# Fixed first experts for each expert stage, router weights loaded a stage earlier, and another order of ranks

### What does this kernel compute?

```python
def moe(h, w_router, b_corr, w_g, w_u, w_d, ws_g, ws_u, ws_d):
    ...
    scores = jax.nn.sigmoid(h @ w_router)            # route()
    sel = scores + b_corr                            # 4 of 8 groups, then the top 8 experts of them
    ...
    # per expert: the tokens that chose it, in blocks
    hid = jax.nn.silu(xb @ w_g[e]) * (xb @ w_u[e])   # 1024 -> 256
    return (hid @ w_d[e]) * wt[:, None]              # 256 -> 1024
    ...
    return shared + routed
```

### What does the change do?

The diff touches four things. `route` no longer loads the router's weights; `mix_out` does, as the first transfer of its own queue, into the table `slot_row` that is free then, with another pairing of rows in the layout. The sort key gets a term (`favour`) that puts experts 0, 1 and 2 first whatever their token counts. The loads of these three therefore need no table: they are issued once the shared expert's weights have landed, the one whose place is the scratch space of the selection (place 3) once the selection is done. `RANKS` of both layers is replaced.

```diff
 RANKS = [
-    [18, 23, 21, 13, 24, 58, 52, 17, 50, 59, 22, 57, 43, 9, 60, 48, 20, 16, 30, 34, 19, 4, 39, 10, 51,
...
+    [0, 1, 2, 30, 14, 58, 48, 40, 44, 27, 21, 22, 23, 59, 57, 37, 18, 12, 43, 26, 20, 60, 41, 42, 11, 46,
...
-    [0, 5, 10, 15, 52, 20, 25, 30, 35, 53, 40, 45, 50, 3, 54, 8, 13, 18, 23, 55, 28, 33, 38, 43, 56, 48,
...
+    [0, 1, 2, 38, 30, 52, 42, 32, 12, 17, 46, 53, 37, 16, 6, 44, 31, 54, 50, 14, 23, 28, 21, 55, 24, 15,
...
+def router_weights(tr):
+    return tr.slot_row[:, :, 0:2 * NE].bitcast(F32)
...
             def _(sp):                                             # in mix_out
+                sp.dma_start(router_weights(tr), tr.dram["w_router"][layer].rearrange("(p q k) e -> p q (k e)", q=QUADS, k=2)) \
+                    .then_inc(router_loaded, 16)
...
             def _(sp):                                             # in route
-                sp.dma_start(wr, dr["w_router"][layer].rearrange("(p k) e -> p k e", k=KD)).then_inc(loaded, 16)
                 sp.dma_start(bias[:], dr["b_router"][layer:layer + 1].to_broadcast([P, NE])).then_inc(loaded, 16)
...
+                sp.wait_ge(s_loaded, 32)
+                for g in range(PRELOADED):
+                    if HOMES[layer][0][g] == SCRATCH:
+                        sp.wait_ge(picked, 1)
+                    load_gate_up(sp, tr, layer, ring, gu_landed[g], g, HOMES[layer][0][g])
+                    load_down(sp, tr, layer, ring, down_landed[g], g, HOMES[layer][0][g])
                 sp.wait_ge(rows_set, 1)
-                for g in range(PRELOADED):
-                    e = sp.value_load(tr.blocks[OWNERS:OWNERS + 1, g:g + 1], min_val=0, max_val=NE - 1)
-                    load_gate_up(sp, tr, layer, ring, gu_landed[g], e, HOMES[layer][0][g])
-                    load_down(sp, tr, layer, ring, down_landed[g], e, HOMES[layer][0][g])
...
-                pe.wait_ge(loaded, 32)
+                pe.wait_ge(router_loaded, 16)
...
-                link(nc.vector.scalar_tensor_tensor(order_key[:], lanes[:], float(NE), iota[:, 0:NE],
-                                                    ALU.mult, ALU.subtract))
+                link(nc.vector.scalar_tensor_tensor(order_key[:], lanes[:], float(NE), favour,
+                                                    ALU.mult, ALU.add))
...
+        favour = T * NE * np.maximum(PRELOADED - np.arange(NE), 0) - np.arange(NE)
```

More of the change, by code:

```diff
@@ L1201, in even_mixer, with mix_out @@
                     gla_outputs(tr, early[:, 0, :], qa, qb, kb, v, sm, gs, cat)
-                mix_out(tr, layer, cat, tile_major(cat), list(range(NT)), w_out[:], out_loaded)
-        feed_forward(tr, layer, cat, list(range(NT)))
+                router_loaded = nc.alloc_semaphore("router_loaded_e")
+                mix_out(tr, layer, cat, tile_major(cat), list(range(NT)), w_out[:], out_loaded, router_loaded)
+        feed_forward(tr, layer, cat, list(range(NT)), router_loaded)
 def mod_vector(tr, layer, i, s):
     return tr.mod_row[layer, i, s:s + 1, :].to_broadcast([P, D])
-def mix_out(tr, layer, cat, vT, tiles, w, w_loaded):
+def router_weights(tr):
+    return tr.slot_row[:, :, 0:2 * NE].bitcast(F32)
+def mix_out(tr, layer, cat, vT, tiles, w, w_loaded, router_loaded):
     nc = tr.nc
@@ L1387, in carve, with route @@
     return parts
-def route(tr, layer, vT, picks, tiles, ring, xg, s_hT, s_sg, gu_landed, down_landed):
+def route(tr, layer, vT, picks, tiles, ring, xg, s_hT, s_sg, gu_landed, down_landed, router_loaded):
     nc, dr = tr.nc, tr.dram
     n_t = len(tiles)
-    HALF, HOTS, SHARED = n_t // 2, 2, 4
+    HALF, HOTS, SHARED, SCRATCH = n_t // 2, 2, 4, 3
     order = load_order(layer)
     with Phase(nc) as ph:
-        wr, sel, m8, lT = carve(ring[:, 3, :], KD * NE, n_t * NE, n_t * NG * 8, HALF * P)
-        wr, sel = wr.rearrange("p (k e) -> p k e", k=KD), sel.rearrange("p (n e) -> p n e", e=NE)
+        sel, m8, lT = carve(ring[:, SCRATCH, :], n_t * NE, n_t * NG * 8, HALF * P)
+        wr, sel = router_weights(tr), sel.rearrange("p (n e) -> p n e", e=NE)
         m8, lT = m8.rearrange("p (n g x) -> p n g x", g=NG, x=8), lT.rearrange("p (n t) -> p n t", t=P)
@@ L1407, in route @@
         before, name = ph.sb("before", [P, P]), ph.sb("name", [P, NT, TOPK])
-        sorting = ph.sb("sorting", [P, 8, NE])
+        sorting = ph.sb("sorting", [P, 9, NE])
         rank_at, wide_of, ready, limit, steady, is_filler, home = (sorting[:, x, :] for x in range(7))
-        own = sorting[:, 7, 0:1]
+        own, favour = sorting[:, 7, 0:1], sorting[:, 8, :]
         quad, row_of = ph.sb("quad", [P, 1]), ph.sb("row_of", [P, 1])
@@ L1454, in route @@
         sorted_ps, codes_ps = by_place[:, 0:2, :], by_place[:, 2, :]
-        loaded, tabled = ph.sem("router_loaded"), ph.sem("tables_loaded")
+        loaded, tabled = ph.sem("bias_loaded"), ph.sem("tables_loaded")
+        ph.adopt([router_loaded])
         by_expert, lT_read, logits, scored = (ph.sem(x) for x in ("by_expert", "logits_read", "logits", "scored"))
@@ L1492, in _ @@
                         lo = tiles[0] + hf * HALF
-                        mm = nc.tensor.matmul(by_e[hf * NE:(hf + 1) * NE, :, :], wr[:, k, :], vT[:, lo:lo + HALF, k, :],
+                        mm = nc.tensor.matmul(by_e[hf * NE:(hf + 1) * NE, :, :], wr[:, k // 2, k % 2 * NE:(k % 2 + 1) * NE], vT[:, lo:lo + HALF, k, :],
                                               start=(k == 0), stop=(k == KD - 1))
@@ L1595, in _ @@
                 nc.vector.tensor_copy(lT, by_e[:]).then_inc(lT_read, 1)
-                dve.wait_ge(loaded, 32)
+                dve.wait_ge(loaded, 16)
                 dve.wait_ge(scored, 1)
@@ L2330, in load_down, with feed_forward @@
         .then_inc(landed, 16)
-def feed_forward(tr, layer, cat, tiles):
+def feed_forward(tr, layer, cat, tiles, router_loaded):
     n_t = len(tiles)
@@ L2346, in feed_forward @@
         s_sg = [ring[:, 4, EXPERT_W - 512 * (i + 1):EXPERT_W - 512 * i] for i in range(2)]
-        route(tr, layer, tile_major(cat), picks, tiles, ring, xg, s_hT, s_sg, gu_landed, down_landed)
+        route(tr, layer, tile_major(cat), picks, tiles, ring, xg, s_hT, s_sg, gu_landed, down_landed, router_loaded)
         experts(tr, layer, cat, ring, xg, picks, tiles, s_hT, s_sg, gu_landed, down_landed)
@@ L2854, in odd_mixer @@
                     w[:], tr.dram["w_out_o"][0].rearrange("(p k) n -> p k n", k=KD)).then_inc(out_loaded, 16))
-            mix_out(tr, layer, cat, tile_major(cat), list(range(CT, NT)), w, out_loaded)
-        feed_forward(tr, layer, cat, list(range(CT, NT)))
+            router_loaded = nc.alloc_semaphore("router_loaded_o")
+            mix_out(tr, layer, cat, tile_major(cat), list(range(CT, NT)), w, out_loaded, router_loaded)
+        feed_forward(tr, layer, cat, list(range(CT, NT)), router_loaded)
 def build(nc, dram, out):
@@ L2921, in _constants @@
         alike = np.tile(np.stack([[r for _, _, r in order], 3 * steady, ready, limit, steady, ~steady, homes])[None], (P, 1, 1))
-        sorting.append(np.concatenate([alike, np.tile(own[:, None, None], (1, 1, NE))], 1))
+        favour = T * NE * np.maximum(PRELOADED - np.arange(NE), 0) - np.arange(NE)
+        sorting.append(np.concatenate([alike, np.tile(own[:, None, None], (1, 1, NE)), np.tile(favour, (P, 1, 1))], 1))
     band = np.stack([np.concatenate([zero, zero, np.where(i >= j, 0.0, NEG), zero, np.where(i <= j, 0.0, NEG)], 1),
```

### What did one profiled run look like?

How to read it: one execution, slowest core, us unless ns; L and a number is a source line. 1 busy time by engine, 2 the same in 40 slices (tenths; PEclk the granted TensorE clock), 3 DMA queues, 4 the chain that set the end, 5 groups by cost and what they waited for, 6 DMA issues and landing times. The chain is left out here.

```text
span 2583.1 us, 42313 instructions
## 1 busy us (share of the span) xinstructions
PE 2308.9 (89%) x14794; PEld 962.7 (37%) x14795; DVE 1081.3 (42%) x2295; ACT 440.8 (17%) x994; POOL 722.2 (28%) x869
## 2 busy tenths in 40 slices
PE   6989887696899999999988799899589999999986
PEld 3554344543532333333323444554233232223222
DVE  3999375633642333333326412332453232332325
ACT  2221254321000000000011311331100000000012
POOL 0111102111244554545430000000135454454420
PEclk8999788898999999999999899999899999999998
DMA  8667001201589999999959310011169999999967
GB/s 302 213 211 261 20 1 49 72 33 64 194 334 405 386 413 412 408 391 381 382 226 391 107 42 0 1 66 41 64 259 365 412 409 380 410 398 386 360 277 303
DMA packets 152357, 634.92 MB, mean 246 GB/s; under 512 B 41628, under 2 KB 48392, under 8 KB 101952
## 3 DMA queue, kind: packets, MB, share of 16 engines
q1 hardware_dynamic: 97984, 496.11, 48.6%
q0 software_dynamic: 48656, 127.52, 13.6%
q10 hardware_dynamic: 5616, 10.04, 1.1%
HBM read 600.50 MB, written 65.13 MB: 258 GB/s over the span
## 5 line engine op out<-in xcount | busy, mean ns | idle before, releaser
L2028 PE MATMUL p_gu<-ring,p_xT 128*32 128x512 f32 (+1 forms) x7040 | 792.9, 603 | 32.2 <-DMA ring<-in_w_exp_up 24.5
L1957 POOL DMA_INDIRECT xg<-rows_x,p_idx x448 | 456.1, 1018 | 200.7 <-issue 106.8
L2028 PEld LDWEIGHTS p_gu<-ring,p_xT 128*32 128x32 f32 x7040 | 220.6, 111 | 520.2 <-issue 509.0
L2044 PE MATMUL p_y<-ring,p_hT 128*32 x3520 | 397.8, 592 | 2.4 <-DVE p_hT L2217 2.4
L2213 DVE TENSOR_TENSOR p_sg<-p_gu,p_sg 128x256 f32<-128x256 f32 x110 | 46.7, 425 | 556.6 <-ACT p_sg L2129 556.6
L2207 DVE STREAM_TRANSPOSE p_xT<-xg 128x1024 f32<-128x1024 f32 x112 | 231.7, 2069 | 13.1 <-DMA xg<-rows_x,p_idx 13.1
L2044 PEld LDWEIGHTS p_y<-ring,p_hT 128*32 128x32 f32 x3520 | 114.3, 110 | 264.7 <-issue 264.7
L2223 DVE COPY p_ys<-p_y 128x512 f32<-128x512 f32 x110 | 76.1, 692 | 294.9 <-PE p_y L2044 289.7
L2129 ACT ACTIVATE p_sg<-p_gu 128x256 f32<-128x256 f32 x110 | 42.1, 383 | 822.5 <-PE p_gu L2028 822.5
L1971 POOL DMA_INDIRECT rows_y<-p_ys,p_y_idx x110 | 113.1, 1028 | 97.0 <-POOL p_y_idx L1968 97.0
L2135 ACT COPY p_ys<-p_y 128x512 f32<-128x512 f32 x110 | 64.4, 585 | 342.7 <-PE p_y L2044 342.7
(11 more groups left out here) (455 smaller groups left out, 2416.3 us busy)
## 6 DMA issues: line engine op xcount, KB each, us to landing
ring<-in_w_exp_gate SPq DMA_DIRECT2D x128, 1024.0 KB, 15.4
ring<-in_w_exp_up SPq DMA_DIRECT2D x128, 1024.0 KB, 20.9
ring<-in_w_exp_down SPq DMA_DIRECT2D x128, 1024.0 KB, 20.2
ring<-rows_y SPq DMA_DIRECT2D x80, 512.0 KB, 10.9
decays<-in_w_mod POOLq DMA_DIRECT2D x24, 1024.0 KB, 6.5
cat_e<-in_w_mod POOLq DMA_DIRECT2D x16, 1024.0 KB, 6.0
p_wmod<-in_w_mod SPq DMA_DIRECT2D x4, 2048.0 KB, 14.0
xg<-rows_x,p_idx POOLq DMA_INDIRECT x448
```

The costliest lines, as they stand in the source:

```text
L1957: nc.gpsimd.indirect_dma_start(out=xg[q][:, part * D // QUADS:(part + 1) * D // QUADS], out_offset=None, in_=tr.rows_x[:, :].rearrange("t ...
L2028: mm = nc.tensor.matmul(gu[q][rows, :], xT[q][:, k, rows], (mine if j else other)[:, :, k, :], start=(k == 0), stop=(k == KD - 1))
L2044: mm = nc.tensor.matmul(yb[half][rows, :], hT[q][:, k, rows], (mine if j else other)[:, k, cols], start=(k == 0), stop=(k == 1))
```

### How long did it take before?

| what | us |
| --- | --- |
| time before, median of three (lowest to highest) | 2609.04 (2602.4 to 2618.84) |
| the profiled execution: its time, its span | 2585.11, 2583.1 |
| TensorE busy / VectorE busy in the span | 2308.9 (89%) / 1081.3 (42%) |
| gate-and-up matmuls of the experts (L2028), idle just before them | 792.9, 32.2 |
| down matmuls of the experts (L2044) | 397.8 |
| expert weights: 384 loads of 1024 KB each, median time to landing | 15.4 to 20.9 |
| HBM read | 600.50 MB |

### Did it help?

Change in run time: -1.1%.

The changed kernel takes 2579.99 us (median of four, 2576.93 to 2583.49) against 2612.18 us of the kernel before (median of four): ratio 0.9893, 95% interval 0.9862 to 0.9923. By this ratio it is about 28 us less; the two medians lie 32 us apart. The profiled execution took 2578.36 us, its span is 2576.4 us.

What follows compares the result with a forecast made beforehand. The prediction took idle TensorE at both routing starts and transfers in layer 1's steps as the limits. Savings of 18 + 9 + 3 = 30 us, and a few more, off 2609 gave 2577 us, between 2555 and 2600.

Steps and rivals of the forecast that it cites:

- Start of the routing: At both routing starts TensorE idles 10.57 and 10.69 us; earlier router weights were to take 9 us off each layer, 18 in all.
- the sentence that everything in the routing hangs on its first matmuls: Claim that all routing work depends on the matmuls awaiting router weights and bias, behind the 18 us expected.
- Early loads of experts 0 to 2: Loading the first three experts earlier was said to buy little by itself; layer 0's old loads landed before the first step.
- Layer 1's steps: A fourth steady expert ahead of the waiting filler was to use idle transfer time at 1900 to 1960 us: 8 to 10 us.
- share 1.00, 402 GB/s: Layer 1's steps were read as bound by transfers, so that only a DMA engine that stood idle could give time back.
- Layer 0's steps: TensorE waits only 5.8 us for weights in this whole stage, so the new order could give some 3 us.
- The way to the other side: Experts 0 to 2 first spoil packing; six more steps of 10.9 us in one layer, about 2656 us; slower by over 1%: 0.07.

### Why the time came out as predicted, and the reasons partly did not

The forecast was 2577 us, from a sum of 30 us and a few more off 2609; measured were 2579.99 us, a ratio of 0.9893. The cause of the gain is twofold. Loading the router's weights a stage earlier, alone, gave a ratio of 0.9965 (0.9934 to 0.9997), about 9 us. The rest comes from the expert steps, and there from the new order of the loads, which shortens TensorE's waits for weights: layer 1's steps went from 607.6 and 608.7 us in two traces of the kernel before to 598.0 and 597.3 us in two traces after (waits 18.8 and 18.0, then 9.9 and 11.1 us), and with that layer's old list put back (experts 0 to 2 still first) to 634.9 us with 40.3 us of waits; the kernel then took 2614.02 us, where the change with its first loads issued late took 2573.01 us on the same chip.

- **Start of the routing, 18 us expected (9 in each layer): mis-sized, and the sentence that everything in the routing hangs on its first matmuls was the wrong step.** The idle time ahead of them did go: the first router matmul comes 8.9 us (layer 0) and 9.0 us (layer 1) sooner after the mixing stage's first transpose. But what hangs on them is the choice of experts; TensorE's own queue holds the shared expert's products next, whose weights are issued some 2 us into the phase and landed 9.0 us after that in the kernel before, 10.0 us in the changed one. TensorE now waits 2.42 and 4.54 us for them, and the rank matmul behind the products runs 21.3 and 20.4 us after the first router matmul, not 19.2 and 14.4. So 2.1 and 6.0 us were given back; 10 us are left of 18. With the rank matmul put ahead of the products it came 18.5 and 14.1 us after the first matmul. That was no gain, since the way from the rank matmul to the first expert step then grew by 11.7 and 9.7 us: in the old kernel the products had been hidden in a stretch where VectorE was choosing. Part of the old idle time could have gone without moving a load: the router's weights had landed 4.6 us after their issue, and the wait ended only with the bias, 8.6 us after its own, which these matmuls do not read. That was not tried.
- **Early loads of experts 0 to 2, nothing expected: no gain shows.** With these loads issued late again the kernel took 2573.01 us, ratio 0.9872, no slower than with early loads (0.9893 and 0.9854 in two runs); an effect of a few us would not show in these intervals.
- **Layer 1's steps, 9 us expected: right in size (about 10 us), wrong in place.** I put the gain into the idle transfer time behind the first steps, where the load queue waits for the choosing of weights. That wait did shrink, from 19.8 to 7.1 us, but the queue then stood for some 27 us before a place that was still in use, and the first 60 us moved less than before, 247 against 277 GB/s. The gain lies further on: in the six windows of 60 us behind, TensorE did 3176 matmuls instead of 3082, at 406 instead of 402 GB/s. My reading of "share 1.00, 402 GB/s" as full rate over 240 us hid a dip: the mean is one of stretches at 410 and one at 378 GB/s, where the changed kernel stays between 408 and 412 GB/s through five windows. That filling this dip is what pays is not shown, since over the first 420 us both kernels moved nearly the same; what is shown is that TensorE waits less for weights, and that the stage's matmuls take it 575.0 and 576.0 us in the two traces after, 579.1 and 578.0 before. Which loads of the new list do it stays open. Nor is fixing the first three experts harmless: with the old list, and the two exchanges of ranks that go with it, it made layer 1's steps 27 us longer than before (634.9 against 607.6), and the new list wins that back and 10 us more.
- **Layer 0's steps, 3 us expected: more.** TensorE's waits for weights there, 5.8 to 7.2 us in three traces with the old list, are 0.2 and 0.3 us in the two after: nearly all of them went, where the forecast took half. The steps take 651.7 and 645.9 us after. Before, two traces with the old list and ordinary times have 659.9 and 659.7 us, the exceptionally quick first one 642.7. Against the ordinary ones the gain is 8 to 14 us, of which 6 to 7 us are those waits; the quick one had as many waits for weights (5.8 us), but 1.2 us instead of 12 us of idle time to which the profile gives no cause. Why was not found. With the lower 8, 10 + 10 + 8 is the measured 28 us.
- **The way to the other side, packing spoiled by the fixed experts: it did not come.** All 58 and 52 steps were kept (TensorE has 5685 and 5096 instructions in them before and after); what the fixing cost with the old list came as waits for weights, not as steps.

The sum was right because errors cancelled, which is luck: 18 us expected and 10 found at the routing, 12 expected and about 18 found in the steps.

### What carries over to other kernels?

When an idle gap is closed by an earlier load, look for the next operand in the same engine's queue: work that had been free inside the gap's shadow may now stand ahead of the critical instruction. Read a stage that is bound by transfers in short windows and by its waits, and not by its mean: a mean share of 1.00 hid a dip, and one wait of the load queue that was shortened by 13 us was followed by another of 27 us. And before a loading order is tuned, trace the kernel twice; here two traces of the same code differ by 17 us in one stage.

### What did the runs show of the hardware?

The plateau of the transfers in layer 1's steps after the change is 408 to 412 GB/s in five windows of 60 us, with expert weights, gathers and stores together. The Trainium skill, page "DMA: Bandwidth & Descriptors", section "Where 436 GB/s comes from", gives 435 GB/s as the ceiling of the fabric and about 358 as the limit of the memory's side, which it says binds loads from there; this trace stays below the first and above the second, and the measurement decides.

In layer 1 the same 16 instructions of shared products took 7.14 us in the kernel before, at a granted clock of 1.00, right behind other matmuls, and 10.05 us after, where TensorE had stood idle for 4.54 us ahead of them: the granted clock of 1852.2 to 1862.1 us is 0.70, a stretch partly at 1.2 and partly at 2.4 GHz. The rows before, after, and with the router's weights early alone, where they took 10.11 us:

```profile
1851.40:1858.60 7.20, 7.15 (x20) 3.06 (x16) 6.27 (x64) 1.68 (x3) 0.00 (x0) 1.00 0.01 3
1852.20:1862.10 9.90, 9.86 (x16) 4.26 (x17) 4.67 (x30) 0.00 (x0) 0.00 (x0) 0.70 0.94 376
1858.00:1868.40 10.40, 10.00 (x17) 4.34 (x18) 5.09 (x34) 0.00 (x0) 0.00 (x0) 0.69 0.08 29
```

In the last row hardly anything is transferred (DMA share 0.08), so it is not the early loads that slow the products. So of the 6.0 us given back there, 2.9 us are the clock. In layer 0 the 16 products took 8.49 instead of 5.44 us, at 0.64 instead of 1.00: 3.0 us, more than the 2.1 given back. The Trainium skill, page "TensorE: Matmul & The Clock Gate", section "Part 1: The HAM clock gate (the "warmup" mystery)", says that the throttled clock is the default and activity releases it; the trace agrees, by the same 0.70.
